# One trunk layer on one core: overflow work moved into its path, residual split, slot rows in three matmuls, b issued by ScalarE

## The chip, the core and the metric

The kernel runs on one core of one Trainium2 chip. The metric is device microseconds of one execution. TensorE is the matmul engine (PE), VectorE is DVE, ScalarE is ACT, POOL is GpSimd, SP is the engine that only issues DMAs. ScalarE and POOL issue DMAs too, each on a queue of its own: q1 is SP's, q10 is ScalarE's, q0 is POOL's.

## What is computed

One layer of a hybrid backbone, on 128 context and 256 latent tokens of 1024 channels, all float32:

```python
h = rms_norm(x, norm1_g) * (1 + sc1) + sh1          # sc, sh, g from silu(c) @ w_ada + b_ada
proj = h @ w_in                                      # S5 input, Fourier input, two branch gates
y_s5 = s5_branch(u_s5, ..., b_re, b_im, c_re, c_im)  # bbar = (abar - 1) / lam * b
x = x + g1 * ((gate_a * (y_s5 @ w_proj_s5) + gate_b * (y_f @ w_proj_f)) @ w_out)
h = rms_norm(x, norm2_g) * (1 + sc2) + sh2
x = x + g2 * moe(h, ...)                             # 64 experts of width 256, 6 per token, and a shared one
y = rms_norm(x, final_norm_g)
```

The arrays b_re and b_im are (2 directions, 48 groups, 64 states, 16 channels); the S5 branch needs them with the states of two groups on the 128 partitions, so that one contiguous run in memory is 16 floats, 64 bytes. In the MoE each expert multiplies the tokens sent to it by w1, w3 and w2 (1 MB each, 192 MB in all).

## The kernel before

The program is four blocks with a barrier of all engines after each.

**Block 1** (from L239) prepares the S5 branch. SP (L247 to L268) loads constants, the rows of lam, log_dt and the states, and then w_ada and w_in through a ring of five slots (`NR`): five loads go out at once, the sixth waits until TensorE has used the first (`ring_used`). ScalarE (L320) issues x_prompt, the first tile of x_sample and two halves of k_pos, then works: Silu of the conditioning vectors, `squares(0)` and `squares(1)` for the norms, Exp and Sin for the S5 parameters, then the issue of x_sample's second tile (`x_tile(2)`), `squares(2)`, and the copies of the transposed c (L370, `ct_ok`). POOL issues c_re and c_im (L277), then b_re and b_im (L280), three small vectors (L281 to L283), and builds the C table (L313 to L317) once `ct_ok` is given. VectorE follows ScalarE's parameters step by step (L515 to L579), normalises tile 2 (L522), and then runs `bp_level` (L586 to L603): first on b, then on powers, to the B table; L638 gives `bp_ok`. The rest of the block (L358 on ScalarE, L478 on TensorE) follows.

**Blocks 2 and 3** do the scan, the projections, the first residual, the second norm, the router and the shared expert.

**Block 4** (L1467) does the routed experts. A host-made `PLAN` puts the 64 experts into 7 static batches of 3 or 4 rounds, 27 rounds in all; a round holds 128 slots of one to three experts. Weights go through a ring of 5 slots (`slot`; the fifth is `sb_W`), loaded by SP in the order of the rounds. For a batch TensorE gathers the tokens (L1612) with a one-hot matrix S, and for each round does `slot_rows(p)` (L1561, L1563), `hidden(p)` (L1575), `turned(p)` (L1582) and `down(p)` (L1596); `scatter` (L1547) adds two rounds back to the tokens. VectorE's order is written out by hand in `body`: `gates(p)` (L1790) reduces the gate column that `slot_rows` has left in bank 7, `hidden(p)` (L1796) multiplies, `down(p)` (L1803) forms the low part of the result, `next_slots()` builds S for the next batch, `add` (L1741) adds the scatter's banks to ACC. `slot_rows(p)` writes bank 7 again, so it waits for `gates(p - 1)`:

```python
wait_last(pe, gate_col_ok, rd(1, p))
for j in range(NT):
    nc.tensor.transpose(bank[7][:, j * P:(j + 1) * P], S[:, j, P * p:P * p + P].bitcast(F32), ident)
for j in range(NT):
    ins = nc.tensor.matmul(bank[7][:, TOK:TOK + width], S[:, j, P * p:P * p + P],
                           gates_r[:, j], start=j == 0, stop=j == NT - 1)
```

Tokens that find no place in the static batches would go through a loop of overflow batches, `If(more > 0)` in `batches`; with these inputs it is not entered. Its preparation stands in the last static batch on VectorE: `rounds`, `round_experts` (five times, L1763 to L1767), `round_batches`, the `Tail` items and tiles (L1873 to L1889) and `tail_slots`. After the last batch `residual(j)` adds the last two rounds to ACC (L1741), multiplies by the gate g2b (L1905) and adds X (L1906), and `output(j)` normalises (L1912 to L1915); X, g2b and the norm's vector are loaded by SP after the last `hidden` (L1523 to L1527).

## Time and profile before

| | us |
|---|---|
| three runs | 1085.2, 1087.58, 1091.76 |
| median | 1087.58 |
| profiled execution, its own time | 1090.29 |
| its span | 1088.4 |
| busy: TensorE / VectorE / ScalarE / POOL | 925.6 / 470.2 / 188.3 / 115.3 |

TensorE's mean granted clock was 0.93 of full speed, and the DMA queues moved 272.52 MB. The profile is one execution. Its stretch table gives each engine's busy time in a window; the chain of waits follows the program back from its last instruction, at each step to what released it; a timeline lists one engine's instructions with the idle time before each and what ended it. The rows ahead of the prediction are from these views.

### The profile page before, as it was taken

What the parts mean: (1) busy time and instruction counts of PE and PEld (TensorE: products, weight loads), DVE (VectorE), ACT (ScalarE), POOL (GpSimd) and SP (SyncE); (2) the same over time, 40 slices, a digit from 0 to 9 for tenths busy, and PEclk for the clock granted to TensorE, in tenths of its full rate; (3) what the DMA queues carried; (4) which work ended last, traced back from release to release, by engine and by line L of the source; (5) the groups of instructions that cost most, each with busy time, mean ns of one, the idle gap of its engine ahead of it and who ended that gap; (6) DMA issues with size and microseconds to landing.
All of it is one profiled execution on the core that took longest, in us unless ns stands there. A gap on an engine that the chain in (4) does not pass through costs nothing.

```text
span 1088.4 us, 14302 instructions
## 1 busy us (share of the span) xinstructions
PE 925.6 (85%) x5613; PEld 498.3 (46%) x5613; DVE 470.2 (43%) x1103; ACT 188.3 (17%) x390; POOL 115.3 (11%) x121
## 2 busy tenths in 40 slices
PE   1719609899999899997989999999999999989883
PEld 1204208576557655443654533534535435435342
DVE  4499990125981213324532323223223232232976
ACT  3210001332003300014121111121021111111112
POOL 4599930000000000000000000000000000000000
PEclk9759859799999899997989999999999999989998
DMA  9926503602104471201099989999999999999931
GB/s 294 315 103 232 193 0 118 194 1 79 39 0 187 155 279 58 116 0 58 1 405 387 404 356 428 412 426 425 415 427 425 414 426 427 427 426 395 391 112 64
DMA packets 50364, 272.52 MB, mean 250 GB/s; under 512 B 5755, under 2 KB 14363, under 8 KB 22003
## 3 DMA queue, kind: packets, MB, share of 16 engines
q1 hardware_dynamic: 48694, 267.31, 61.0%
q10 hardware_dynamic: 768, 2.67, 0.8%
q0 software_dynamic: 832, 1.59, 0.6%
q8 instruction: 46, 0.75, 0.3%
q14 instruction: 24, 0.20, 0.0%
HBM read 268.30 MB, written 3.24 MB: 249 GB/s over the span
## 4 chain that ended last, share of the span: by engine, by line
PE 39%; DVE 4%; DMA 3%; issue 2%; ACT 1%; SPq 1%; DVEq 0%
PE bank L1575 16%; PE bank L1596 8%; PE bank L1612 7%; PE bank L1547 6%; DMA sb<-w 3%; PE bank L1582 1%; PE bank L1561 1%; ACT sb_Y L1666 0%; PE bank L1563 0%; DVE sb L1741 0%; SPq L978 0%; DVE sb L1905 0%; DVE sb L1765 0%; DVE sb L1766 0%; DVE sb L1767 0%
## 5 line engine op out<-in xcount | busy, mean ns | idle before, releaser
L1575 PE MATMUL bank<-sb 128*32 128x512 f32 (+2 forms) x1024 | 200.4, 606 | 2.2 <-DMA sb<-w 2.2
L1575 PE MATMUL bank<-sb_W,sb 128*32 128x512 f32 (+1 forms) x448 | 92.8, 644 | 13.2 <-issue 13.2
L1596 PE MATMUL bank<-sb 128*32 128x512 f32 (+2 forms) x512 | 99.3, 598 | 1.1 <-ACT sb L1661 1.1
L749 PE MATMUL bank<-early 128*128 128x384 f32 x256 | 89.7, 499 | 0.0
L1547 PE MATMUL bank<-sb_Y,sb_ST 128*128 128x512 f32 x324 | 83.7, 409 | 3.9 <-DVE sb L1741 2.2
L1575 PEld LDWEIGHTS bank<-sb 128*32 128x32 f32 (+2 forms) x1024 | 56.4, 117 | 66.1 <-issue 66.0
L1741 DVE TENSOR_TENSOR sb<-sb,bank 128x512 f32<-128x512 f32 x84 | 57.7, 687 | 65.2 <-PE bank L1547 64.5
L1612 PE MATMUL bank<-sb_S,sb_H 128*128 128x512 f32 (+1 forms) x336 | 79.3, 396 | 5.3 <-ACT sb_H L1696 4.0
L1612 PEld LDWEIGHTS bank<-sb_S,sb_H 128*128 128x128 f32 x336 | 63.7, 195 | 23.9 <-issue 9.8
L1547 PEld LDWEIGHTS bank<-sb_Y,sb_ST 128*128 128x128 f32 x324 | 55.9, 188 | 36.7 <-DVE sb L1741 14.8
L1803 DVE TENSOR_TENSOR sb_Y<-bank,sb_Y 128x512 fp32r<-128x512 f32 x54 | 37.2, 691 | 71.4 <-ACT sb_Y L1666 71.3
L749 PEld LDWEIGHTS bank<-early 128*128 128x128 f32 x256 | 46.9, 191 | 28.9
L1575 PEld LDWEIGHTS bank<-sb_W,sb 128*32 128x32 f32 (+1 forms) x448 | 27.2, 121 | 68.1 <-issue 67.9
L465 PE MATMUL bank<-early 128*128 128x384 f32 x96 | 34.6, 516 | 23.5 <-ACT early L381 23.5
L1666 ACT ACTIVATE sb_Y<-bank 128x512 fp32r<-128x512 f32 x54 | 32.3, 597 | 110.6 <-PE bank L1596 110.6
L1796 DVE SCALAR_TENSOR_TENSOR sb<-sb,bank 128x256 f32<-128x256 f32 x27 | 13.0, 480 | 85.0 <-ACT sb L1657 83.0
L1596 PE MATMUL bank<-sb_W,sb 128*32 128x512 f32 (+1 forms) x224 | 44.6, 610 | 3.2 <-ACT sb L1661 3.2
L1657 ACT ACTIVATE sb<-bank 128x256 f32<-128x256 f32 x27 | 10.4, 385 | 210.3 <-PE bank L1575 210.3
L478 PE MATMUL bank<-sb 128*32 128x128 f32 x192 | 15.1, 305 | 36.6 <-ACT sb L358 36.6
L1783 DVE COPY sb<-bank 128x512 f32<-128x512 f32 (+1 forms) x28 | 18.8, 672 | 55.9 <-PE bank L1612 55.9
L1076 PE MATMUL bank<-sb 128*128 128x512 f32 x96 | 41.5, 593 | 1.7 <-DVE sb L1226 1.7
L1596 PEld LDWEIGHTS bank<-sb 128*32 128x32 f32 (+2 forms) x512 | 26.0, 115 | 29.7 <-issue 28.1
(309 smaller groups left out, 1214.2 us busy)
## 6 DMA issues: line engine op xcount, KB each, us to landing
sb<-w SPq DMA_DIRECT2D x156, 1024.0 KB, 17.3
sb_W<-w SPq DMA_DIRECT2D x36, 1024.0 KB, 15.4
early<-w_ada SPq DMA_DIRECT2D x24, 1024.0 KB, 13.8
early<-w_in SPq DMA_DIRECT2D x12, 1024.0 KB, 10.0
sb<-w_out SPq DMA_DIRECT2D x1, 4096.0 KB, 16.0
sb<-ada_dram SPq DMA_DIRECT2D x8, 512.0 KB, 13.8
early<-w_proj_s SPq DMA_DIRECT2D x1, 2560.0 KB, 15.9
early<-w_glu SPq DMA_DIRECT2D x1, 2304.0 KB, 9.9
```

The costliest lines, as they stand in the source:

```text
L465: ins = nc.tensor.matmul(bank[3 + f % 2][:, 0:TOK], w_a[c][:, f * P:(f + 1) * P], hT[:, c, :], start=c == 0, stop=c == KC - 1)
L478: ins = nc.tensor.matmul(bank[kk_bank[f % 3]][32 * q:32 * q + 32, c0:c0 + P], Cpad[:, r, dq, :], BP[:, r, dq].rearrange("p s h -> p (s h)" ...
L749: ins = nc.tensor.matmul(bank[m % 2][:, 0:TOK], w[:, c, P * (m % 2):P * (m % 2) + P], hT[:, c, :], start=c == 0, stop=c == KC - 1)
L1076: ins = nc.tensor.matmul(bank[4 + n][:, :], GLT[:, m, j * P:(j + 1) * P], w_o[:, m, 512 * n:512 * n + 512], start=m == 0, stop=m == KC - 1)
L1547: ins = nc.tensor.matmul(bank[m % 2][:, :], ST[:, p, j * P:(j + 1) * P], YR[:, x, p % 2, 512 * h:512 * h + 512], start=p == ps[0] and x == ...
L1575: ins = nc.tensor.matmul(bank[2 + p % 2][c0:c0 + w, :], XT[:, c, P * p + c0:P * p + c0 + w], slot13[k][:, :, c, :], start=c == 0, stop=c = ...
L1596: ins = nc.tensor.matmul(bank[y_bank[p][h]][c0:c0 + w, :], hidT[:, f, c0:c0 + w], slot2[k][:, f, 512 * h:512 * h + 512], start=f == 0, sto ...
L1612: ins = nc.tensor.matmul(bank[c % 2][:, 0:B.slots], part[:, j, c * P:(c + 1) * P], S[:, j, 0:B.slots], start=j == 0 and x == 0, stop=j == ...
L1666: nc.scalar.activation(YR[:, 0, p % 2, 512 * h:512 * h + 512], bank[y_bank[p][h]][:, :], ACT.Copy).then_inc(y_high, 1)
L1741: tt(ACC[:, j, 512 * h:512 * h + 512], ACC[:, j, 512 * h:512 * h + 512], bank[m % 2][:, :], ALU.add).then_inc(acc_ok, 1)
L1783: nc.vector.tensor_copy(XT[:, c, 0:B.slots], bank[1][:, 0:B.slots]).then_inc(xt_dve, 1)
L1803: tt(YR[:, 1, p % 2, cols_], bank[y_bank[p][h]][:, :], Y[:, 0, p % 2, cols_], ALU.subtract).then_inc(y_low, 1)
```

## The change

It makes several edits in one step. The overflow preparation leaves the last batch: `rounds` and the count of overflow batches move to batch 1, the rest into the `If`. X, the gate g2b and the norm's vector go into the fifth ring slot once its last expert is through. `before_residual(j)` forms X + ACC * g2b of everything but the last two rounds inside the last batch, and `residual` multiplies the scatter's bank by g2b and adds it, 512 columns at a time. `slot_rows` is three matmuls against `sb_g`, which now holds gates and halves of an identity matrix; ScalarE's copy picks the one-hot columns out of bank 7, and four small operations on VectorE fill the identity halves at the start of block 4. b_re and b_im are issued by ScalarE ahead of its first activation. The memory for POOL's DMA descriptors is halved.

```diff
-                for r, name in enumerate(("b_re", "b_im")):
-                    pool.dma_start(BL[:, r], i[name][0].rearrange("d (q a) n h -> (a n) (d q) h", a=2)).then_inc(s_b, 16)
                 pool.dma_start(g1n, i["norm1_g"][0].rearrange("(p c) -> p c", c=KC)).then_inc(s_dg, 16)
...
                 x_tile(1)
                 act.dma_start(at(o_H, D), i["k_pos"][0:P, :]).then_inc(s_pos[0], 16)
                 act.dma_start(at(o_H + D, D), i["k_pos"][P:2 * P, :]).then_inc(s_pos[1], 16)
+                for r, name in enumerate(("b_re", "b_im")):
+                    act.dma_start(BL[:, r], i[name][0].rearrange("d (q a) n h -> (a n) (d q) h", a=2)).then_inc(s_b, 16)
                 act.wait_ge(zero_ok, 1)
...
+        GC, GW = 4 * 4, 4 * 4 + P // 2
...
-        sb_g = ctx.enter_context(nc.sbuf_tensor("sb_g", [P, NT * 2 * 2 * BATCH], F32R))
+        sb_g = ctx.enter_context(nc.sbuf_tensor("sb_g", [P, NT * 2 * GW], F32R))
         by_row = lambda v: v.rearrange("p (j n) -> p j n", j=NT)
-        X = by_row(at(o_V, NT * D))
-        g2b = at(o_A, 2 * D).rearrange("p (r n) -> p r n", r=2)
-        fin_g = at(o_A + 2 * D, D)
+        X = by_row(slot[RING - 1][:, 0:NT * D])
+        g2b = slot[RING - 1][:, 4 * D:6 * D].rearrange("p (r n) -> p r n", r=2)
...
+        gates_id = sb_g[:, :].rearrange("p (j x c) -> p j x c", j=NT, x=2)
+        slot_bank = bank[7][:, 0:NT * 2 * GW].rearrange("p (b c) -> p b c", c=GW)
...
-        def batches(eng, body):
+        def batches(eng, body, first=None, after=None):
 
             for b in range(NB):
                 body(Static(b))
             eng.wait_ge(tail_ok, 1)
             more = eng.value_load(ids[0:1, 0:1], min_val=0, max_val=MAXT // BATCH)
             with eng.If(more > 0):
+                if first:
+                    first()
                 with eng.Fori(0, more) as b:
                     body(Tail4(b))
+                if after:
+                    after(Tail4(more).tail_batch)
             return Tail4(more)
 
         with nc.Block() as block:
...
-                assert all(round_of[max(range(k, E, RING))] <= N_ROUNDS - 2 for k in (0, 1))
+                last = round_of[max(range(RING - 1, E, RING))] + 1
+                sp.wait_ge(h_mm, last)
+                sp.dma_start(X, x2_dram).then_inc(fin_in, 16)
+                sp.dma_start(fin_g, i["final_norm_g"].partition_broadcast(P)).then_inc(fin_in, 16)
+                sp.wait_ge(y1_mm, last)
+                for r in range(2):
+                    sp.dma_start(g2b[:, r, :], ada_dram[r, 5 * D:6 * D].partition_broadcast(P)).then_inc(fin_in, 16)
                 sp.wait_ge(tail_ok, 1)
                 more = sp.value_load(ids[0:1, 0:1], min_val=0, max_val=MAXT // BATCH)
                 with sp.If(more > 0):
+                    sp.wait_ge(tail_ok, 2)
                     with sp.Fori(0, more) as b:
                         for x in range(2):
                             e = [sp.value_load(ids[0:1, bass.ds(b * BATCH + (TAIL_RING * x + k + 1), 1)], min_val=0, max_val=E - 1)
                                  for k in range(TAIL_RING)]
                             half(b * 4 + (N_ROUNDS + 2 * x), lambda k: bass.ds(e[k], 1))
-                sp.wait_ge(h_mm, more * 4 + N_ROUNDS)
-                sp.dma_start(X, x2_dram).then_inc(fin_in, 16)
-                for r in range(2):
-                    sp.dma_start(g2b[:, r, :], ada_dram[r, 5 * D:6 * D].partition_broadcast(P)).then_inc(fin_in, 16)
...
                         wait_last(pe, gate_col_ok, rd(1, p))
                         for j in range(NT):
-                            nc.tensor.transpose(bank[7][:, j * P:(j + 1) * P], S[:, j, P * p:P * p + P].bitcast(F32), ident)
-                        for j in range(NT):
-                            ins = nc.tensor.matmul(bank[7][:, TOK:TOK + width], S[:, j, P * p:P * p + P],
-                                                   gates_r[:, j], start=j == 0, stop=j == NT - 1)
+                            ins = nc.tensor.matmul(bank[7][:, 2 * GW * j:2 * GW * j + 2 * GW], S[:, j, P * p:P * p + P],
+                                                   sb_g[:, 2 * GW * j:2 * GW * j + 2 * GW], start=True, stop=True)
                         ins.then_inc(slot_rows_mm, 1)
 
...
-                        nc.scalar.activation(ST[:, p], bank[7][:, 0:TOK], ACT.Copy).then_inc(slot_rows_ok, 1)
+                        nc.scalar.activation(ST[:, p].rearrange("p (b c) -> p b c", c=P // 2), slot_bank[:, :, GC:GW], ACT.Copy
+                                             ).then_inc(slot_rows_ok, 1)
...
+                FIRST = 4 * (MAXT // BATCH) + 1
+
+                def overflow_first():
+
+                    count = [0]
+
+                    def first_step(ins):
+                        count[0] += 1
+                        ins.then_inc(tail_step, 1)
+                        dve.wait_ge(tail_step, count[0])
+
+                    for m in range(0, MAXT, BATCH):
+                        round_experts(m, first_step)
+                    nc.vector.tensor_copy(ids[:, 1:1 + MAXT], idx_f).then_inc(tail_ok, 1)
+                    for j in range(NT):
+                        ins = nc.vector.memset(ACC[:, j], 0.0)
+                    first_step(ins)
+                    assert count[0] == FIRST, count
+
+                def overflow_last(n):
+
...
+                def before_residual(j):
+
+                    if j == 0:
+                        dve.wait_ge(fin_in, 64)
+                    step(tt(ACC[:, j], ACC[:, j], g2b[:, min(j, 1)], ALU.mult))
+                    step(tt(X[:, j], X[:, j], ACC[:, j], ALU.add))
...
-                    if B.last:
+                    if not tail and B.b == 1:
                         rounds()
-                        round_experts(0)
+                        round_batches()
                     gates(0)
                     hidden(0)
-                    if B.last:
-                        round_experts(BATCH)
-                        round_experts(2 * BATCH)
                     gates(1)
                     hidden(1)
-                    if B.last:
-                        round_experts(3 * BATCH)
-                        round_experts(4 * BATCH)
-                        round_batches()
-                    if tail:
-                        tail.items()
-                        tail.tile(0)
                     down(0)
                     gates(2)
                     if n_rounds == 4:
                         hidden(2)
-                        if tail:
-                            tail.tile(1)
                         gates(3)
                         down(1)
-                        if tail:
-                            tail.tile(2)
-                            tail.end()
                         next_slots()
                         hidden(3)
                         add(bt, 0)
+                        if B.last:
+                            before_residual(0)
                         down(2)
+                        if B.last:
+                            before_residual(1)
                         down(3)
+                        if B.last:
+                            before_residual(2)
                     else:
                         down(1)
                         next_slots()
...
+                for x in range(2):
+                    step(ts(gates_id[:, :, x, 0:GC], ident[:, 0:GC].unsqueeze(1).to_broadcast([P, NT, GC]), 0.0, None, ALU.mult))
+                    nc.vector.tensor_copy(gates_id[:, :, x, GC:GW], ident[:, 64 * x:64 * x + 64].unsqueeze(1).to_broadcast([P, NT, P // 2]))
...
-                    add(n, -6, (2 * j, 2 * j + 1))
-                    if j == 0:
-                        dve.wait_ge(fin_in, 64)
-                    dve.wait_ge(acc_ok, n(12, 2 * j - 3))
-                    step(tt(ACC[:, j], ACC[:, j], g2b[:, min(j, 1)], ALU.mult))
-                    tt(X[:, j], X[:, j], ACC[:, j], ALU.add).then_inc(x3_ok, 1)
+                    for h in range(2):
+                        m, cols_ = 2 * j + h, slice(512 * h, 512 * h + 512)
+                        dve.wait_ge(scatter_mm, n(12, m - 5))
+                        tt(ACC[:, j, cols_], bank[m % 2][:, :], g2b[:, min(j, 1), cols_], ALU.mult).then_inc(acc_ok, 1)
+                        dve.wait_ge(acc_ok, n(12, m - 4))
+                        ins = tt(X[:, j, cols_], X[:, j, cols_], ACC[:, j, cols_], ALU.add)
...
-    nc = bacc.Bacc("TRN2", target_bir_lowering=False, num_devices=1, dynamic_dma_scratch_size=8192)
+    nc = bacc.Bacc("TRN2", target_bir_lowering=False, num_devices=1, dynamic_dma_scratch_size=4096)
```

ScalarE's queue at the start of block 1 (early and sb are buffers), before:

```order
L326 DMA early<-x_sample 128x1024
L339 DMA early<-k_pos 128x1024
L340 DMA early<-k_pos 128x1024
L344 ACT_TABLE_LOAD
L344 ACTIVATE sb<-sb 128x8 x2
```

and now:

```order
L324 DMA early<-x_sample 128x1024
L337 DMA early<-k_pos 128x1024
L338 DMA early<-k_pos 128x1024
L340 DMA sb<-b_re 128x48x16
L340 DMA sb<-b_im 128x48x16
L344 ACT_TABLE_LOAD
L344 ACTIVATE sb<-sb 128x8 x2
```

The two b loads, 128 x 48 runs of 16 floats each, stand ahead of the Silu of L344, and `x_tile(2)` comes behind them in the same queue.

VectorE in the last batch, from the end of `rounds` (L1756) to `gates(0)` (L1790), before:

```order
L1756 TENSOR_TENSOR sb<-sb 128x64
L1763 TENSOR_TENSOR sb<-sb 1x512
L1764 TENSOR_TENSOR sb<-sb 1x512
L1765 TENSOR_TENSOR sb<-sb 1x512
L1766 TENSOR_TENSOR sb<-sb 1x512
L1767 TENSOR_REDUCE sb<-sb 1x8
L1790 TENSOR_REDUCE sb<-bank 64x1
```

VectorE in the same batch now, from `gates(3)` on:

```order
L1828 TENSOR_REDUCE sb<-bank 128x1
L1841 TENSOR_TENSOR sb_Y<-bank,sb_Y 128x512 x2
L1834 SCALAR_TENSOR_TENSOR sb<-sb,bank 128x256
L1739 TENSOR_TENSOR sb<-sb,bank 128x512 x6
L1805 TENSOR_TENSOR sb<-sb,sb_W 128x1024
L1806 TENSOR_TENSOR sb_W<-sb_W,sb 128x1024
L1841 TENSOR_TENSOR sb_Y<-bank,sb_Y 128x512 x2
```

The five rows of `round_experts` (L1763 to L1767, five times) and the Tail's rows are gone from the batch; L1805 and L1806 (`before_residual`) stand once after `add` (L1739) and once after each of the last two `down` (L1841).

VectorE behind the branch over the overflow loop, for one j, before:

```order
L1741 TENSOR_TENSOR sb<-sb,bank 128x512
L1904 REGISTER_ALU
L1905 TENSOR_TENSOR sb<-sb 128x1024
L1906 TENSOR_TENSOR sb<-sb 128x1024
```

and now, for one half of a j:

```order
L1933 TENSOR_TENSOR sb<-bank,sb_W 128x512
L1934 REGISTER_ALU
L1935 TENSOR_TENSOR sb_W<-sb_W,sb 128x512
```

Two adds out of the banks (L1741) and two 1024-wide operations for each j have become two pairs of 512-wide ones.

## Rows read from the trace of the kernel before

**Rows 1.** Stretch table: busy us (instructions) of each engine, granted clock, DMA share, GB/s.
```profile
558.00:1010.00 452.00, 432.07 (x2815) 212.51 (x2819) 132.21 (x259) 72.47 (x145) 0.00 (x0) 0.98 0.99 414
...
1010.00:1030.00 20.00, 17.65 (x126) 6.19 (x120) 18.87 (x38) 2.95 (x6) 0.00 (x0) 0.91 1.01 427
```
**Rows 2.** Chain of waits, 1000 to 1090: start, us, engine and line.
```profile
1011.55 0.68 DVE sb L1763
...
1038.02 0.90 PE bank L1561 x3
...
1039.37 4.53 PE bank L1596 x32
```
**Rows 3.** Timeline of TensorE, last batch: start, us; idle before it in brackets.
```profile
1023.30 0.55 PE L1561 MATMUL bank<-sb,sb_S 128*128 128x128 f32 x3 [2.35 <-DVE sb L1790]
...
1024.02 8.78 PE L1575 MATMUL bank<-sb 128*64 128x512 f32 x32
...
1038.02 0.90 PE L1561 MATMUL bank<-sb,sb_S 128*128 128x128 f32 x3 [4.78 <-DVE sb L1790]
```
**Rows 4.** The same view, the same piece of an earlier batch.
```profile
717.81 3.64 PE L1596 MATMUL bank<-sb 128*32 128x512 f32 x32
...
721.38 0.55 PE L1561 MATMUL bank<-sb,sb_S 128*128 128x128 f32 x3
...
722.10 7.07 PE L1575 MATMUL bank<-sb 128*32 128x512 f32 x64
```
**Rows 5.** Timeline of VectorE, end of the program.
```profile
1065.96 0.69 DVE L1803 TENSOR_TENSOR sb_Y<-bank,sb_Y 128x512 fp32r<-128x512 f32 x1 [1.03 <-ACT sb_Y L1666]
...
1068.01 0.69 DVE L1741 TENSOR_TENSOR sb<-sb,bank 128x512 f32<-128x512 f32 x1 [1.36 <-PE bank L1547]
...
1069.64 1.23 DVE L1905 TENSOR_TENSOR sb<-sb 128x1024 f32<-128x1024 f32 x1
...
1072.05 1.47 DVE L1741 TENSOR_TENSOR sb<-sb,bank 128x512 f32<-128x512 f32 x2
```
**Rows 6.** Timeline of VectorE, start of the program.
```profile
34.42 1.23 DVE L515 TENSOR_TENSOR early<-early 128x1024 f32<-128x1024 f32 x1 [1.51 <-DMA early<-x_sample]
...
38.58 0.75 DVE L522 TENSOR_SCALAR early<-early,sb 128x1024 f32<-128x1024 f32 x1
...
48.07 0.36 DVE L601 TENSOR_TENSOR sb<-sb 128x192 f32<-128x192 f32 x1 [8.74 <-DMA sb<-b_im]
```
**Rows 7.** Timeline of ScalarE (ACTq: its DMA issues), first 165 us.
```profile
2.14 1.19 ACTq L340 DMA_DIRECT2D early<-k_pos  x1
...
9.81 1.28 ACT L344 ACT_TABLE_LOAD   x1 [9.81 <-DMA sb<-c]
...
162.05 0.60 ACT L358 ACTIVATE sb<-bank 128x512 f32<-128x512 f32 x1 [38.30 <-DVE sb L638]
```
**Rows 8.** Timeline of POOL, its first table operation.
```profile
41.21 0.51 POOL L313 TENSOR_TENSOR sb<-sb 128x192 f32<-128x192 f32 x1 [2.87 <-ACT sb L370]
```
**Rows 9.** Stretch table, the end of VectorE's tables.
```profile
146.00:162.00 16.00, 0.00 (x0) 0.00 (x0) 15.45 (x21) 0.00 (x0) 0.04 (x1) 0.50 0.00 0
```
**Rows 10.** DMA queues from 6 to 8 us: packets, MB, share of 16 engines.
```profile
q10 hardware_dynamic: 114, 0.43, 80.4%
...
q1 hardware_dynamic: 110, 0.01, 5.3%
```
**Rows 11.** SP's issues of 1024 runs: the line's ns min/median/max; two in the timeline.
```profile
L683 SPq DMA_DIRECT2D early<-w_in x8: 540/658/3412, 197.4 to 276.0; - x8
...
200.03 6.24 SPq L683 DMA_DIRECT2D early<-w_in  x2
```
**Rows 12.** DMA issues, first 70 us: count, KB, median us to landing.
```profile
early<-k_pos ACTq DMA_DIRECT2D x2, 512.0 KB, 10.3
```
**Rows 13.** Timeline of SP's DMA issues.
```profile
2.11 1.17 SPq L262 DMA_DIRECT2D sb<-lam_re  x1
```
**Rows 14.** Waits of SP's queue, first 70 us: us, times, longest.
```profile
SPq L257 <- PE bank L428: 39.7, 9, 23.6
```

More of the change, by code:

```diff
@@ L1440, in tail_batch @@
             def tail_batch(self, per, off=0):
-                return self.b * per + (per + off)
+                return self.b * per + off
             def experts(self, p):
@@ L1756, in rounds, with round_batches, round_experts @@
                     step(tt(pfx, cum_ex, n_ex, ALU.subtract))
-                def round_experts(m):
+                def round_batches():
+                    step(ts(five, iota[0:1, 0:5], float(BATCH), cum_ex[0:1, E - 1:E], ALU.mult, ALU.is_lt))
+                    step(nc.vector.tensor_reduce(n_more, five, AX_X, ALU.add))
+                    nc.vector.tensor_copy(ids[:, 0:1], n_more).then_inc(tail_ok, 1)
+                def round_experts(m, step):
                     row1 = lambda v: v[0:1].unsqueeze(1).to_broadcast([1, BATCH, E])
@@ L1776, in body @@
                 def body(B):
                     bt, rd = B.per_batch, B.per_round
-                    tail = Tail(B.tail_batch) if B.tail or B.last else None
+                    tail = Tail(B.tail_batch) if B.tail else None
                     n_rounds = len(B.rounds)
-                    gate_b = bank[7][:, TOK:TOK + 8 * n_rounds].rearrange("p (x k) -> p x k", x=2)
+                    if tail:
+                        tail.items()
+                        for j in range(NT):
+                            tail.tile(j)
+                        tail.end()
+                        dve.wait_ge(pm_ok, B.tail_batch(1, 1))
+                        tail_slots(bt(1, 1))
```

42 lines of the change are left out of this document (17 added, 25 removed).

## The prediction

> **What bounds the kernel now.** I read four things in this order: the stretch table, the chain of waits, the timelines at both ends, and the table of DMA queues. The stretch table gives the routed experts away [rows 1]: from 558 to 1010 us the DMA engines are 0.99 busy and move 414 GB/s, and TensorE has its full clock (0.98) nearly throughout. What the change takes from an engine inside this stretch is worth nothing: the next weights set the pace. Only its two ends and the start of the program can gain.
>
> At the end the chain [rows 2] leaves TensorE and DMA and runs on VectorE from 1011.55 to about 1037: first `round_experts` (five times five operations of 0.6 to 0.7 us), then the Tail items, all for the overflow loop. TensorE stands behind them: 2.35 us before `slot_rows(2)` and 4.78 us before `slot_rows(3)` [rows 3], because the small reduction of `gates` that it needs is queued on VectorE behind this work. The output tail is VectorE too: from the first add at 1068.01 it works through 1024-wide operations [rows 5].
>
> At the start VectorE has normalised its last tile at 38.58 + 0.75 = 39.33 and then waits 8.74 us for b_im [rows 6]. From there its tables run to about 162: ScalarE has stood 38.30 us for them when it goes on at 162.05 [rows 7]; what follows is serial. So a microsecond at VectorE's table start is worth up to one at the end of the kernel. POOL builds its own table from 41.21, released by ScalarE's `ct` copies [rows 8], and stops at 146; VectorE then still works 15.45 us alone [rows 9]. The two slow each other, so the end of VectorE's tables moves by something between its own shift and POOL's. I take half-way throughout.
>
> **The change, part by part.**
>
> *Overflow work out of the last batch.* It frees TensorE of both waits (2.35 + 4.78 = 7.13). After such waits TensorE had also lost its clock: `hidden(2)` took 8.78 where the same piece of another batch took 7.07 [rows 3, 4] (1.71), the slot rows of round 3 took 1039.37 - 1038.02 = 1.35 against 722.10 - 721.38 = 0.72 (0.63), and `down(1)` took 4.53 against 3.64 (0.89) [rows 2, 4]. Sum **-10.4**. Late next: the weights. They stream at 427 GB/s up to 1030 [rows 1]; the order of loads is unchanged, `hidden(3)` would move only to about 1034, so they still come first. Bounds -7.1 (the two waits alone, the clock not regained) and -10.4. The three `rounds` operations and `round_batches` move into batch 1, behind the DMA: 0.
>
> *Residual ahead.* Now one j takes 1072.05 - 1068.01 = 4.04 [rows 5]. After: two multiplies out of a bank and two adds, 512 wide, at 0.69 + 0.03 each, 2.9; three times 1.15 saves 3.4. Against it, `before_residual(2)` (two 1024-wide operations, 1072.05 - 1069.64 = 2.41) stands between the last `down` operation (ends 1065.96 + 0.69 = 1066.65) and the first multiply, and VectorE's branch, now inside the 1.36 us idle, comes behind it: 1066.65 + 2.41 + 0.9 = 1069.96, 2.0 later than 1068.01. Net **-1.4**, bounds -3.4 (all hidden) and +0.7. The new loads go out behind the last weights on SP's queue and displace none.
>
> *Slot rows in three matmuls instead of six.* The six take 0.72 [rows 4]. If a 160-column matmul costs what a narrow one does, three take half: 0.36 saved. At a rate four times slower they cost 0.15 more. Only 7 of 27 rounds lie where TensorE sets the pace (batch 0 has 3, the last has 4): 7 x 0.3 = **-2.1**, bounds -2.5 and +1.0. Four new small operations on VectorE at the entry of the stage, at most 0.36 each like its 192-wide one [rows 6]: **+1.0**.
>
> *b on ScalarE's queue.* This term is the large one and its sign is open. b is 2 x 6144 runs of 64 bytes. In the table of queues for 6 to 8 us [rows 10], q10 (ScalarE, rows of 4 KB) sends 114 packets with 0.43 MB, one for each row, and q1 (SP, small rows) 110 packets with 0.01 MB: a run is a packet, and the queues take turns packet by packet, whatever the size. q1's cost 0.053 x 32 engine-us / 110 = 15 ns each; by bytes at q10's rate (0.804 x 32 / 114 = 226 ns for 4 KB) a run would be 3.5 ns. Nearest in kind is the 15, so b needs 768 per engine x 15 ns = 11.8 us with the engines to itself. It stands behind k_pos, which lands at 2.14 + 10.3 = 12.4 [rows 7, 12].
>
> Second, issuing waits when many runs are queued: of SP's issues of 1024 runs each the shortest took 0.54 us, but the fourth and fifth of a row of five took 6.24 together [rows 11]. Each issue of b is 6144 runs. ScalarE therefore stays in its issue until about 3 x 64 runs per engine are left, some 3 us before b has landed, and its first activation, now at 9.81 [rows 7], waits. Does SP wait too? At 2.11 and 2.14 SP and ScalarE were both held, 1.17 and 1.19 us, at the same moment [rows 7, 13], with different things queued. I read this as one shared issuer, and so SP's five w_ada loads wait behind b. b then meets only POOL's c: it lands at 12.4 + 11.8 = 24, ScalarE goes on at about 21, 11 us late. All its work up to VectorE's table start is serial with it; only the 1.51 us that VectorE waits for x_sample now [rows 6] fall away. VectorE starts at 39.33 + 11 - 1.5 = 48.8 (+0.8 against 48.07), POOL at 41.21 + 9.5 (+9.5). Half-way: **+5**, bounds +1 and +10.
> [...]
>
> Sum: -10.4 - 1.4 - 2.1 + 1.0 + 5 = **-7.9 us**. Against the profiled execution (1090.29, span 1088.4) that is 1082.4; that execution lies 2.7 above the median of the runs, 1087.58, so as a median **1080**.
>
> **The rivals.** A difference under 0.5% (5.4 us) is about what cannot be told from no change.
>
> 1. *b lands early.* If b gets more than its turn, it is there before 39.33 and ScalarE is not held: VectorE starts 8.7 sooner, POOL at the same time, half-way -4.4. Sum -17.3, **1070**. Against it speak 114 to 110 packets; for it, that the trace shows no run of 64 bytes on such a queue.
> [...]
>
> [...]
>
> 3. *The end gives nothing.* The last weights become the wait, or VectorE's 1024-wide additions delay the last two `down`: then -10.4 falls to about -5 and, with the +5 of b, the sum to -2.5: **1085**. The rows speak against it: VectorE idles over 1 us before these operations now, as in the 1.36 before the first add [rows 5].
>
> **How the numbers follow.** Forecast 0.41, rival 1 0.17, rival 2 0.37 (0.23 with the issue held, 0.14 without), rival 3 0.05. The forecast's own range is 1074 to 1086; of its 0.41 some 0.30 are faster by over 0.5%. Faster: 0.30 + 0.17 + 0.02 of the rest = 0.49. Slower by over 0.5%: 0.14 of the held rival (with 15 ns), 0.14 of the other, 0.28. Within: 0.23. The range must take in rival 1 with its bounds (1066) and rival 2 up to near 1101.
>
> **What would show it.** Right: `slot_rows(2)` and `(3)` of the last batch without a wait, `hidden(2)` near 7.0; one j of the tail near 2.9 and its first operation 2 us after now's distance; ScalarE's first activation near 21 with two long b issues before it; SP's w_ada issues behind them; VectorE's table start near 49 and POOL's near 51. Wrong: an activation near 10 and a table start near 39 (rival 1), w_ada issued by 8 us and a table start past 57 (rival 2), a DMA wait in the last batch (rival 3).

## The result and the profile after

The changed kernel takes 1093.3 us (median of 20 runs, 1089.74 to 1095.77), the kernel before 1090.2 (median of 20): ratio 1.004, 95% interval 1.0029 to 1.0051. One of the 20 runs of the kernel before took 3194.91 us and is left out of the ratio; the others lie from 1085.2 to 1092.13. So the change is slightly slower, within what was called no change, and not faster as forecast. The profiled execution has a span of 1094.0 us against 1088.4, 5.6 more. Marks in the two traces, one execution each, show where that comes from:

| us | before | after |
|---|---|---|
| VectorE's / POOL's tables start | 48.07 / 41.21 | 58.21 / 60.18 |
| tables ready, ScalarE goes on | 162.05 | 175.86 |
| last batch's gather starts | 984.47 | 999.59 |
| last `down` operation on VectorE ends | 1066.65 | 1070.60 |
| first multiply (before: add) of the tail | 1068.01 | 1076.90 |
| end | 1088.4 | 1094.0 |

Up to the tables the change loses 13.8 us; between tables and last batch another 1.3 (984.47 - 162.05 = 822.42, 999.59 - 175.86 = 823.73); the last batch gives back 82.18 - 71.01 = 11.2; the end, from the last `down`, loses 23.4 - 21.75 = 1.65.

**The start.** ScalarE's timeline in the profile after (start, us, engine, line, operation; ACTq are its DMA issues):

```profile
3.30 0.52 ACTq L340 DMA_DIRECT2D sb<-b_re  x1
3.85 27.84 ACTq L340 DMA_DIRECT2D sb<-b_im  x1
31.78 1.28 ACT L344 ACT_TABLE_LOAD   x1 [31.78 <-issue]
...
175.86 0.60 ACT L358 ACTIVATE sb<-bank 128x512 f32<-128x512 f32 x1 [43.83 <-DVE sb L638]
```

The second issue of b holds ScalarE for 27.84 us, so its first activation moves from 9.81 [rows 7] to 31.78. SP's timeline in the same trace:

```profile
5.25 2.81 SPq L257 DMA_DIRECT2D early<-w_ada  x5
```

SP is not held: inside ScalarE's issue it sends five loads in 2.81 us. The first table operations follow, in VectorE's timeline and in POOL's:

```profile
57.54 0.75 DVE L522 TENSOR_SCALAR early<-early,sb 128x1024 f32<-128x1024 f32 x1
58.21 0.35 DVE L601 TENSOR_TENSOR sb<-sb 128x192 f32<-128x192 f32 x1
```

```profile
60.18 0.51 POOL L311 TENSOR_TENSOR sb<-sb 128x192 f32<-128x192 f32 x1 [38.34 <-ACT sb L370]
```

The wait for b_im of 8.74 us [rows 6] is gone, but only because VectorE now comes 19.0 us later to that place (L522 at 57.54 instead of 38.58 [rows 6]), behind ScalarE. The table of DMA queues shows what b did meanwhile, first from 18 to 24 us, then from 28 to 36 (packets, MB, share of 16 engines):

```profile
q1 hardware_dynamic: 282, 2.06, 94.6%
...
q10 hardware_dynamic: 279, 0.02, 4.0%
```

```profile
q10 hardware_dynamic: 11545, 0.74, 100.3%
```

One run of b passes for each w_ada packet, 279 to 282, although a w_ada packet is over a hundred times as large. It holds in short stretches too: in four stretches of 0.4 us from 24.0 on, 22, 20, 18 and 21 runs of b pass beside 24, 19, 19 and 19 packets of SP's queue. When SP's loads are through, b has the engines: 1.003 x 8 us x 16 / 11545 = 11.1 ns a run.

**The last batch.** TensorE's timeline:

```profile
1035.71 0.56 PE L1562 MATMUL bank<-sb_g,sb_S 128*128 128x160 f32 x3
1036.20 7.09 PE L1574 MATMUL bank<-sb 128*64 128x512 f32 x32
...
1043.49 0.54 PE L1562 MATMUL bank<-sb_g,sb_S 128*128 128x160 f32 x3
```

Both waits of [rows 3] are gone, `hidden(2)` takes 7.09 instead of 8.78, and a `slot_rows` takes 1036.20 - 1035.71 = 0.49 instead of 0.72 [rows 4]. TensorE's granted clock is 1.00 from 1031 to 1048; in the kernel before it was 0.57 from 1024 to 1028, behind the first wait, and 0.73 from 1038 to 1044, behind the second.

**The end.** VectorE's timeline, and behind it the chain of waits over its gap:

```profile
1069.91 0.69 DVE L1841 TENSOR_TENSOR sb_Y<-bank,sb_Y 128x512 fp32r<-128x512 f32 x1 [0.86 <-ACT sb_Y L1666]
1070.52 1.22 DVE L1805 TENSOR_TENSOR sb<-sb,sb_W 128x1024 f32<-128x1024 f32 x1
1071.77 1.23 DVE L1806 TENSOR_TENSOR sb_W<-sb_W,sb 128x1024 f32<-128x1024 f32 x1
1076.90 0.69 DVE L1933 TENSOR_TENSOR sb<-bank,sb_W 128x512 f32<-128x512 f32 x1 [3.90 <-issue]
...
1079.76 0.69 DVE L1933 TENSOR_TENSOR sb<-bank,sb_W 128x512 f32<-128x512 f32 x1
```

```profile
1073.03 0.55 DVEq L1459
...
1073.62 0.23 DVEq L1459 
...
1073.95 0.07 DVEq L1460 
1074.02 2.79 issue
...
1076.90 0.70 DVE sb L1933
```

One j takes 1079.76 - 1076.90 = 2.86 instead of 4.04 [rows 5]. But between `before_residual(2)` and the first multiply VectorE stands 3.90 us: it reads the count (L1459), then branches over the `If` (L1460), and the first instruction behind it starts 2.79 us after that branch. In the kernel before, the instructions at the same place (duration in ns, start in us) are:

```profile
L1461 DVEq TENSOR_LOAD <-sb x1: 547/547/547, 1066.0 to 1066.0; - x1
...
L1462 DVEq COMPARE_BRANCH  x1: 72/72/72, 1066.9 to 1066.9; - x1
...
L1739 DVEq FUSED_REGOPS  x1: 46/46/46, 1067.5 to 1067.5; - x1
```

There the jump takes some 0.6 us. What happens in the long jump can be seen in the table of DMA queues from 1074.02 to 1076.81, which has one packet, of instructions:

```profile
q14 instruction: 1, 0.01, 1.1%
```

In the short jump of the kernel before, and in that of run 6 below, no such packet moves; it comes after the jump (the kernel before: between 1068 and 1070; run 6: between 1050.84 and 1052).

### The profile page after: what moved, and what is told of

It is laid out like the page before. It is cut to its first block and busy times, and to the rows that moved or that the text cites. A ratio compares the mean times of both kernels' runs of the same rounds, so it can differ in the third digit from the quotient of the medians.

```text
span 1094.0 us, 14088 instructions
## 1 busy us (share of the span) xinstructions
PE 917.7 (84%) x5532; PEld 492.1 (45%) x5532; DVE 447.2 (41%) x1059; ACT 186.3 (17%) x390; POOL 116.8 (11%) x119
## 5 line engine op out<-in xcount | busy, mean ns | idle before, releaser
L1551 PE MATMUL bank<-sb_Y,sb_ST 128*128 128x512 f32 x324 | 86.2, 418 | 6.8 <-DVE sb L1933 4.8
L1574 PEld LDWEIGHTS bank<-sb 128*32 128x32 f32 (+2 forms) x1024 | 56.9, 116 | 66.3 <-issue 66.0
L1739 DVE TENSOR_TENSOR sb<-sb,bank 128x512 f32<-128x512 f32 x78 | 53.6, 687 | 63.4 <-PE bank L1551 62.8
L1841 DVE TENSOR_TENSOR sb_Y<-bank,sb_Y 128x512 fp32r<-128x512 f32 x54 | 37.3, 691 | 72.8 <-ACT sb_Y L1666 72.8
L1657 ACT ACTIVATE sb<-bank 128x256 f32<-128x256 f32 x27 | 10.4, 385 | 211.4 <-PE bank L1574 211.4
L602 DVE TENSOR_TENSOR sb<-sb 128x192 f32<-128x192 f32 (+2 forms) x32 | 40.7, 1271 | 0.0
```

Of the source, the lines that this page charges most:

```text
L602: step(tt(dest, src[x1], ar, ALU.mult))
L1551: ins = nc.tensor.matmul(bank[m % 2][:, :], ST[:, p, j * P:(j + 1) * P], YR[:, x, p % 2, 512 * h:512 * h + 512], start=p == ps[0] and x == ...
L1574: ins = nc.tensor.matmul(bank[2 + p % 2][c0:c0 + w, :], XT[:, c, P * p + c0:P * p + c0 + w], slot13[k][:, :, c, :], start=c == 0, stop=c = ...
L1739: tt(ACC[:, j, 512 * h:512 * h + 512], ACC[:, j, 512 * h:512 * h + 512], bank[m % 2][:, :], ALU.add).then_inc(acc_ok, 1)
L1841: tt(YR[:, 1, p % 2, cols_], bank[y_bank[p][h]][:, :], Y[:, 0, p % 2, cols_], ALU.subtract).then_inc(y_low, 1)
```

## The experiments

The theory at this point: the loss is b's issue on ScalarE, which is held while SP's loads starve b (rival 2, with the issue held). The main competitors were that the loss lies in the later parts of the change, and that b's queue is harmless when issued at another time. Runs 1 to 5 move b (run 1 also gives POOL more descriptor memory); 6 to 11, all with b on SP, take the last batch and the end apart; 12 takes the overflow work out of the kernel before. Each ratio is to runs of the kernel before made beside that version.

**1. b back on POOL's queue, the rest of the change kept**

```diff
+                for r, name in enumerate(("b_re", "b_im")):
+                    pool.dma_start(BL[:, r], ...).then_inc(s_b, 16)
...
-                for r, name in enumerate(("b_re", "b_im")):
-                    act.dma_start(BL[:, r], ...).then_inc(s_b, 16)
...
-    nc = bacc.Bacc("TRN2", ..., dynamic_dma_scratch_size=4096)
+    nc = bacc.Bacc("TRN2", ..., dynamic_dma_scratch_size=7168)
```

> [...] Theory (ScalarE is held in the issue of b until most of it has moved, and everything up to the table start is late with it): the first activation is back near 10 us, VectorE's table start near 48, ScalarE's wait for the tables ends near 162, and the time is 13.8 us below the changed kernel, about 1079.5. Rival (the halved descriptor memory or POOL's order costs the time): the tables stay near 176 and the time near 1093. Rival (the other edits slow the kernel and b has nothing to do with it): the same, 1093.

1081.8 us, ratio 0.9926 (0.99 to 0.9953). ScalarE's first activation is back at 9.84, VectorE's tables start at 47.83. POOL's timeline:

```profile
48.12 0.84 POOL L283 DMA_DIRECT2D sb<-d_skip  x1 [10.89 <-issue]
49.05 0.52 POOL L313 TENSOR_TENSOR sb<-sb 128x192 f32<-128x192 f32 x1
```

**2. The kernel before with b on ScalarE, nothing else**

```diff
-                    pool.dma_start(BL[:, r], ...).then_inc(s_b, 16)
...
+                    act.dma_start(BL[:, r], ...).then_inc(s_b, 16)
```

> The kernel before with nothing changed but b_re and b_im issued by ScalarE ahead of its first activation. Theory: the first activation near 32 us, the table start near 58, the tables end near 176, time 13.8 us above the kernel before, about 1104. Rival (descriptor memory, or another edit): no change, 1090.

1103.86 us, ratio 1.0132 (1.0103 to 1.0162), as expected. The issue of b_im holds ScalarE 27.48 us, VectorE's tables start at 57.92, and they are ready at 175.59, 13.5 late. This one edit costs 1.3%; the rest of the change is worth 1.0132 - 1.004 = 0.9%, some 10 us, to the good.

**3. b issued by SP, behind the five w_ada loads**

```diff
                 for n in range(len(items)):
+                    if n == NR:
+                        for r, name in enumerate(("b_re", "b_im")):
+                            sp.dma_start(BL[:, r], ...).then_inc(s_b, 16)
                     load(n)
```

> The changed kernel with b_re and b_im issued by SP behind the first five w_ada loads. Theory: ScalarE is free, its first activation near 10; b stands behind w_ada in the same queue, moves alone from about 27 to 35 and lands before VectorE's 39.3; SP is held in the issue to about 34 and sends the sixth w_ada load some 2 us late, which nothing waits for. Table start 39 to 40, tables end near 157, time about 1075. Rival (the late b is itself the cost, whoever issues it): b lands past 45, table start past 45, time 1080 or more.

1074.66 us, ratio 0.9861 (0.9831 to 0.9891), as expected. SP's, VectorE's and ScalarE's timelines:

```profile
8.33 24.62 SPq L270 DMA_DIRECT2D sb<-b_im  x1
33.00 4.46 SPq L257 DMA_DIRECT2D early<-w_ada  x3
```

```profile
38.09 0.36 DVE L602 TENSOR_TENSOR sb<-sb 128x192 f32<-128x192 f32 x1 [1.57 <-DMA sb<-b_im]
```

```profile
155.80 0.60 ACT L359 ACTIVATE sb<-bank 128x512 f32<-128x512 f32 x1 [42.32 <-DVE sb L639]
```

The same hold, 24.62 us, now stands on an engine that had nothing to send until near 31.6 anyway [rows 14] and does no work of its own. b waits in one queue behind the loads and starves behind none. VectorE starts 10.0 earlier than before, the tables are ready 6.25 earlier. So neither b's size nor the hold as such cost the 13.8 us here; it was the work of the engine that was held.

**4. b on ScalarE, but issued behind x_sample's second tile**

```diff
                 x_tile(2)
+                for r, name in enumerate(("b_re", "b_im")):
+                    act.dma_start(BL[:, r], ...).then_inc(s_b, 16)
                 squares(2)
```

> The changed kernel with b_re and b_im issued by ScalarE behind x_tile(2) instead of ahead of its first activation. Theory: nothing that ScalarE does before the issue (to 23.7 us) is late; it is held from then until most of b has moved, near 35, where squares(2) waits for x_sample anyway. Table start 39 to 43, time 1075 to 1079. Rival (b starves turn by turn behind the sixth to eighth w_ada loads): it lands past 55 and ScalarE is held so long, table start past 55, time 1088 or more.

1082.92 us, ratio 0.9948 (0.9929 to 0.9968): a miss in part. ScalarE's hold is 9.77 us and ends at 32.74, when SP's loads are through (12 packets of SP's queue from 30 to 31, none from 31 to 32), as the theory said. But then new w_ada and w_in loads come, and the rest of b starves beside them, as the rival had it: from 40 to 44 us 343 of its runs pass beside 343 packets of SP's queue, from 44 to 48 403 beside 401. VectorE's timeline, ScalarE's, and the queues from 32.75 to 60.8:

```profile
60.75 0.36 DVE L601 TENSOR_TENSOR sb<-sb 128x192 f32<-128x192 f32 x1 [24.25 <-DMA sb<-b_im]
```

```profile
22.97 9.77 ACTq L354 DMA_DIRECT2D sb<-b_im  x1
...
166.67 0.60 ACT L358 ACTIVATE sb<-bank 128x512 f32<-128x512 f32 x1 [19.36 <-DVE sb L638]
```

```profile
q1 hardware_dynamic: 1802, 9.38, 84.0%
q10 hardware_dynamic: 6650, 0.44, 17.2%
```

VectorE starts 12.7 late and yet the tables are only 4.6 late. POOL had started at 38.38, 2.8 early, and the rule gives (12.7 - 2.8) / 2 = +4.9. Why the two share the time can be read in the kernel before, in VectorE's timeline on either side of POOL's end at 146:

```profile
142.67 1.71 DVE L601 TENSOR_TENSOR sb<-sb 128x384 f32<-128x384 f32 x1
...
147.08 0.56 DVE L601 TENSOR_TENSOR sb<-sb 128x384 f32<-128x384 f32 x1
```

The same operation takes 1.71 us beside POOL and 0.56 alone. POOL's L314 takes 0.51 before VectorE starts (at 46.84) and 0.62 beside it (at 48.76). What POOL does while VectorE waits is not done against it later.

**5. b_re on ScalarE, b_im on SP behind w_ada**

```diff
+                    if n == NR:
+                        sp.dma_start(BL[:, 1], ...b_im...).then_inc(s_b, 16)
                     load(n)
...
+                act.dma_start(BL[:, 0], ...b_re...).then_inc(s_b, 16)
```

> The changed kernel with b_re alone issued by ScalarE ahead of its first activation (384 runs per engine) and b_im by SP behind five w_ada loads. Theory (an issue is held only while more than about 400 runs per engine are queued ahead of its last): neither issue is held for long, the first activation is near 10, b moves turn by turn beside w_ada until about 28 and quickly after it, the table start is near 39 and the time near 1075. Rival (any load of b ahead of the activation holds ScalarE until most of it has moved): first activation near 29, table start past 50, 1085 or more.

1080.2 us, ratio 0.9908 (0.988 to 0.9936), a miss. Neither half of b is held: 0.52 us on ScalarE, 0.46 on SP. But what comes next on ScalarE's queue is, in ScalarE's timeline, and VectorE waits for it:

```profile
22.80 10.84 ACTq L326 DMA_DIRECT2D early<-x_sample  x1
```

```profile
38.70 1.22 DVE L516 TENSOR_TENSOR early<-early 128x1024 f32<-128x1024 f32 x1 [6.45 <-DMA early<-x_sample]
```

x_sample's second tile has only 128 rows, and its issue is held 10.84 us behind b_re. VectorE starts at 43.53 (4.5 early), POOL at 45.49 (4.3 late), and the tables are ready at 161.20, hardly before the old 162.05; half-way gives 0.1 before it. Here a queue full of small runs delayed the queue's next user by 10.84 us, although the issue of b_re had taken only 0.52.

**6. b on SP, and an overflow path of fewer instructions**

```diff
-                    for m in range(0, MAXT, BATCH):
-                        round_experts(m, first_step)
+                    round_experts(first_step)
...
-                    for j in range(NT):
-                        ins = nc.vector.memset(ACC[:, j], 0.0)
-                    first_step(ins)
+                    first_step(nc.vector.memset(ACC, 0.0))
```

`round_experts` takes all 40 items at once, and `overflow_last` does its work in three operations.

> b on SP (as after_b_sp), and the overflow path, which these inputs do not enter, written with fewer instructions on VectorE: 126 lie between its branch and the branch's target, 155 in the changed kernel, 113 in the kernel before. Theory (the jump over the path costs 2.8 us instead of 0.6 because the path grew longer than what is already fetched): the jump takes 0.6 again, the first multiply of the tail comes 2.2 us sooner, about 1072.5. Rival (the jump is long because VectorE was busy up to the branch, where it had been idle before it in the kernel before): the jump stays at 2.8 and the time at 1074.7.

1068.7 us, ratio 0.9795 (0.9763 to 0.9828). In VectorE's program the `If` now holds 126 instructions instead of 155; the kernel before had 113 (counted without semaphore instructions and register moves). The chain of waits over the same gap:

```profile
1050.25 0.07 DVEq L1461 
1050.32 0.52 issue
```

The branch takes 0.07 + 0.52 = 0.59 us instead of 0.07 + 2.79 = 2.86. Against run 3 nothing that is carried out was changed; only the path that is jumped over became shorter. The end, from the last `down`, takes 21.0 us instead of 23.4 in run 3, where 2.2 less were expected. The whole time is 6 us under run 3's and below the 1072.5 expected, but the jump did not do that: 2.8 us of it lie ahead of the last batch (its gather starts at 975.90, in run 3 at 978.72), where the two programs do the same.

**7. The same without the overflow path and its branch** (from run 3; every engine's `If` is left out)

```diff
-            more = eng.value_load(ids[0:1, 0:1], min_val=0, max_val=MAXT // BATCH)
-            with eng.If(more > 0):
...
+            return Tail4(0)
```

> b on SP, and the overflow path with its branch left out on every engine (tokens beyond the static batches would be dropped; there are none). Theory: of the 6.3 us between the last down operation and the first multiply only the 2.5 of before_residual(2) are left, and TensorE's own jump (3.9 us, in the shadow of VectorE) goes too: 3.8 us less, about 1070.9. Rival (TensorE's scatter would be late next): 1072 or more.

1067.88 us, ratio 0.9802 (0.9772 to 0.9831). VectorE's timeline:

```profile
1046.60 1.23 DVE L1790 TENSOR_TENSOR sb_W<-sb_W,sb 128x1024 f32<-128x1024 f32 x1
1047.86 0.69 DVE L1917 TENSOR_TENSOR sb<-bank,sb_W 128x512 f32<-128x512 f32 x1
```

The multiply follows at once. So the whole gap (3.90 us in the change, 3.88 in run 3) is the read of the count and the branch. The time is 6.8 us under run 3's, where 3.8 were expected; 4.3 of it lie behind the last `down` (1064.5 - 1045.43 = 19.1 instead of 23.4).

**8. The old residual** (from run 3; `before_residual` left out of the last batch, `residual` as before)

```diff
                         down(3)
-                        if B.last:
-                            before_residual(2)
...
+                    add(n, -6, (2 * j, 2 * j + 1))
```

> b on SP, with the residual as in the kernel before (no before_residual, 1024-wide operations behind the last adds), all else as in the changed kernel. By length of the path: the jump takes 2.8, the first add comes 3.8 us after the last down operation, the chain behind it 17.4: together 21.2 against 20.4 now, about 1075.4. By idle time before the branch (VectorE waits here as in the kernel before): the jump takes 0.6, 18.8 in all, about 1073.1, and the split of the residual cost time.

1071.12 us, ratio 0.9829 (0.9789 to 0.9869). This tests a rival to the length theory, that the jump is dear because `before_residual(2)` keeps VectorE at work up to it. VectorE's timeline:

```profile
1045.17 0.69 DVE L1842 TENSOR_TENSOR sb_Y<-bank,sb_Y 128x512 fp32r<-128x512 f32 x1 [1.02 <-ACT sb_Y L1667]
...
1049.09 1.49 DVE L1740 TENSOR_TENSOR sb<-sb,bank 128x512 f32<-128x512 f32 x2 [3.23 <-PE bank L1552]
```

VectorE comes to the branch as in the kernel before, out of a last `down` for which it had waited 1.02 us (1.03 there [rows 5]), and yet its first add starts 3.23 us after that `down` instead of 1.36. The rival falls; the 155 instructions are still there, and the branch and its jump take 0.07 + 2.76 us. The time itself decides nothing: it lies below both forecasts (1075.4 and 1073.1), because the last batch starts at 974.87, 3.85 ahead of run 3's. From the last `down` to the end it takes 1069.4 - 1045.86 = 23.5 us, in run 3 1073.1 - 1049.71 = 23.4: with the long path, residual ahead is worth nothing; with the short path of run 6 that stretch is 1067.9 - 1046.90 = 21.0.

**9. The six slot-row operations of before** (from run 3)

```diff
-                            ins = nc.tensor.matmul(bank[7][:, 2 * GW * j:2 * GW * j + 2 * GW], ...)
+                            nc.tensor.transpose(bank[7][:, j * P:(j + 1) * P], ...)
+                        for j in range(NT):
+                            ins = nc.tensor.matmul(bank[7][:, TOK:TOK + 32], ...)
```

> b on SP, with slot_rows as six narrow operations again (the gate columns summed in the bank). Theory (three wide matmuls save a quarter of a microsecond in each of the 7 rounds where TensorE sets the pace): 1.7 us slower than after_b_sp, about 1076.4. Rival (the saving is taken back by the wait for ScalarE's copy behind it, and elsewhere by the DMA): no difference, 1074.7.

1075.58 us, ratio 0.9877 (0.9844 to 0.9911), with runs from 1070.3 to 1079.78, against 1074.66 in run 3 and 1076.4 expected: no difference that these times can show. Inside the trace the last batch takes 1045.15 - 973.56 = 71.59 us instead of 1049.71 - 978.72 = 70.99. So the four rounds of the last batch are worth 0.6 us; the 1.7 expected for all seven was not found.

**10. The count read ahead of the last batch** (from run 6)

```diff
             for b in range(NB):
+                if b == NB - 1:
+                    eng.wait_ge(tail_ok, 1)
+                    more = eng.value_load(ids[0:1, 0:1], ...)
                 body(Static(b))
-            eng.wait_ge(tail_ok, 1)
-            more = eng.value_load(ids[0:1, 0:1], ...)
```

> sp_small with the number of overflow batches read into a register ahead of the last static batch on every engine instead of ahead of the branch. The read and its checks (0.9 us on VectorE) leave the stretch between the last down operation and the first multiply: 4.0 us there becomes about 3.1, the time about 0.9 below sp_small. Rival (the read is hidden anyway): 4.0 stays.

1067.53 us, ratio 0.9814 (0.9795 to 0.9833). VectorE's timeline:

```profile
1048.59 0.69 DVE L1932 TENSOR_TENSOR sb<-bank,sb_W 128x512 f32<-128x512 f32 x1 [0.72 <-DVE sb_W L1805]
```

The gap is 0.72 us instead of 1.64, and the end takes 1065.1 - 1045.48 = 19.6 instead of 21.0. The whole time hardly shows it (1.4 us of 1068). With run 6 this is the fastest version of the study that computes all: some 2% under the kernel before and under the change.

**11. `before_residual(2)` between the halves of the last `down`** (from run 10)

```diff
                         for h in range(2):
+                            if B.last and p == 3 and h == 1:
+                                before_residual(2)
```

> sp_hoist with before_residual(2) between the two halves of the last down on VectorE, where it idles 0.86 us, instead of behind them. The last down operation ends about 1.6 us later, and so does TensorE's last scatter; the first multiply then follows it by about 1.4 instead of 3.1: 0.1 to 0.3 us less in all. Rival (TensorE becomes the wait): some tenths slower.

1069.43 us, ratio 0.9823 (0.9806 to 0.9841): no gain, as the rival had it. The last batch becomes 1.5 us longer (72.56 against 71.02), the end only 0.7 shorter.

**12. The kernel before without its overflow path, branch and preparation**

```diff
-            with eng.If(more > 0):
...
-                        rounds()
-                        round_experts(0)
```

> The kernel before with the overflow path, its branch and its preparation left out altogether (with these inputs no token needs it). Theory (the preparation alone held TensorE in the last batch): from the last batch's gather to its last down operation 82.2 us become 71.6, and the branch's part of the 1.4 us ahead of the first add goes as far as TensorE allows: 10.4 to 11.5 us less, about 1078.5. Rival (the last weights are the next wait): 75 or more there, 1083 or more.

1079.87 us, ratio 0.9899 (0.9867 to 0.993): 9.7 us less, where 10.4 to 11.5 were expected. The last batch takes 1056.25 - 984.70 = 71.55 us instead of 82.18: the preparation alone cost 10.6, as forecast (10.4). The price is not the same in every execution: in run 2, where this batch is unchanged, it takes 1080.98 - 997.30 = 83.68, with a granted clock of 0.50 (1051 to 1057) instead of 0.73 (1038 to 1044) behind the second wait. Its end takes 22.15 against 21.75, its first add stands 1.31 behind the last `down` against 1.36: in the kernel before, read and branch cost nothing, being hidden in the wait for the scatter.

## Why the prediction was wrong, step by step

- **Overflow work out of the last batch**: right. -10.4 forecast, -10.6 measured by run 12, with waits gone and clock regained (1.00 for 0.57 and 0.73) as read from [rows 2 to 4]. The weights did not become the wait (rival 3 falls): TensorE waits for no DMA in the last batch.
- **b on ScalarE's queue: the step that failed.** The prediction put it: "I read this as one shared issuer, and so SP's five w_ada loads wait behind b." They did not: SP sent them from 5.25 on while ScalarE alone was held 27.84 us. That both were once held at the same moment [rows 7, 13] did not carry this conclusion; what held them then stays open. Without SP held, b had to share the engines with w_ada, packet for packet (279 to 282), and got 4.0% of them: rival 2 with the issue held. Its two prices were high: a run cost 11.1 ns rather than 15, and ScalarE was released with 6505 runs left (queue table from 31.7 on, 407 per engine) rather than 3 x 64 per engine. So ScalarE was 22 us late and not 26, VectorE's start moved +10.1 and POOL's +19.0, half-way +14.6, measured +13.8. In the place of +5 stands +13.8: 8.8 of the 13.5 us between the forecast sum of -7.9 and the +5.6 of the two traces, and enough by itself to turn the sign. Another 3.1 are the end's, 1.6 the other terms'. That rival 2's 1095 lies close to the 1093.3 measured is in part luck: its +20 for the start was 6.2 too much and its -12.9 for the rest 4.7 more than the -8.2 measured, and the two nearly cancel.
- **Packet by packet: right.** The prediction read this from 114 to 110 packets in 2 us [rows 10], and the runs show it for SP's and ScalarE's queues. A run of b is a packet of ScalarE's queue: 11545 packets carry 0.74 MB, 64 bytes each. (On POOL's queue it is not: in the first 64 us of the kernel before it has 832 packets, with b's 12288 runs carried in them.) The counts are equal for packets of different size: b's runs 279 to SP's 282 of 2.06 MB, in run 4 343 to 343 of 1.54 MB. Equal counts over 6 us would come out of turns of several packets as well; but a w_ada packet takes 0.946 x 6 us x 16 / 282 = 0.32 us of an engine, so five of them in a turn would take 1.6 us and let b's runs through in bursts, while in each of the four stretches of 0.4 us b's runs number about as many as SP's packets.
- **Half-way**: right to 0.8 us, in six kernels. It gave +14.6, +3.8, -6.4 and +4.9 for after and runs 1, 3 and 4, where +13.8, +3.8, -6.25 and +4.6 were measured; run 2 (+9.9 and +18.7, +14.3) had +13.5, run 5 (-4.5 and +4.3, -0.1) had -0.85.
- **Residual ahead**: the mechanism right, the branch mis-sized. One j takes 2.86 (2.9 forecast), and from the tail's first operation to the end the chain shrinks from 1088.4 - 1068.01 = 20.4 to 1094.0 - 1076.90 = 17.1, by 3.3 where 3.4 were forecast. But the first multiply stands 1076.90 - 1070.60 = 6.3 behind the last `down` instead of 1.36, where 3.3 were forecast (2.4 of `before_residual(2)` and 0.9 of the branch, for which the prediction shows no row). The branch took 3.90 and not 0.9: the jump is longer, 2.86 for 0.59, and the read of the count, some 0.9, which in the kernel before began beside the last `down` (at 1066.0), now begins behind `before_residual(2)` (at 1073.03). Forecast -1.4, measured +1.65; with the short path (run 6) the stretch is 21.0 against 21.75, -0.75.
- **Slot rows**: -2.1 forecast. A round gives 0.23 less on TensorE, the last batch 0.6 in all. The rate four times slower, which no row shows, did not appear: the three wide ones take 0.49, not 0.72 + 0.15. Nothing of batch 0's three rounds is visible. It isn't excluded either: from the tables to the last batch's gather run 3 takes 822.9 us and run 10, which does the same there, 818.2.
- **Entry operations**: +1.0 forecast. The four stand from 567.82 to 568.75 in VectorE's timeline, 0.9 us; that the end moves by as much is not shown, for the same reason.

Sum as measured: +13.8 + 1.3 - 11.2 + 1.65 = +5.6 us.

## What to carry to other kernels

Before moving a load of many small runs to another queue, ask which engine issues it and what that engine must do next: here an issue ended only with 407 runs per engine left, the issuing engine stood 27.84 us until then, and beside a stream of large packets one run went per packet (279 to 282). Given to the engine that had nothing to do in that time, in the queue of the stream itself, the load cost next to nothing (VectorE waited 1.57 us for it). Work that was moved into a path never taken was not free here either, as the jump over it stood on the path to the end and took 2.86 us, where over the shorter path of run 6 it took 0.59: see how long the branch takes, not only what it skips.

## What was not expected of the hardware

- An issue of 6144 runs of 64 bytes behind another of 6144 held its engine 24.62 us (run 3), 27.48 (run 2) and 27.84 (the change). In the change it was released with 407 runs per engine left, in run 4 with 416. For x_sample's 128 rows in run 5 the release came with about 70 left per engine, so no single count fits both; what the limit is stays open.
- A jump over 113 or 126 instructions took VectorE some 0.6 us, over 155 it took 2.83 to 2.86 in the change and runs 3 and 8. In each of the three long ones a packet of the instruction queue q14 moved (in the change between 1074.8 and 1075.1), in the short ones of the kernel before and of runs 6 and 10 none. So the long jump looks like a wait for instructions; that it waits for just this packet is not shown, nor whether the length of the path counts or the place where the jump lands, nor where between 126 and 155 the step lies.
- TensorE's own branch over its part of the overflow path took 3.32 us in the kernel before, 3.76 in the change and 3.36 in run 6, whose program for TensorE is that of the change. It ended before VectorE's last `down` did (1065.8 against 1066.65, 1070.2 against 1070.60, 1046.1 against 1046.90) and held nothing up.
- POOL's last small issue (d_skip, 3 KB) waited 10.89 us behind b with descriptor memory of 7168 (run 1) and not at all with 8192 (before), where b's own two issues had waited 10.79 and 11.04. With 4096 and b on ScalarE (the change) it waited 9.75.
